# RWKV-7 recurrence of a two-layer trunk: loads spread over the pair, output gate at the pair's end, level halves alternating, Q and R moved in one matmul

## The chip, the cores and the metric

The kernel runs on one core of a Trainium2 chip. The metric is the device time of one execution in microseconds (us), lower is better. Engines: TensorE (PE; its weight loads are PEld), VectorE (DVE), ScalarE (ACT), GpSimd (POOL), and SyncE (SP), which issues the DMAs.

## What is computed

One inference step of a trunk of two layers: an RWKV-7 time mixer and a dilated attention layer, each followed by a gated convolutional feed-forward network. The change touches only the mixer's recurrence over 16 heads of width 64, on 1024 prompt tokens and 8 x 8 sampled ones:

```python
def step(S, inp):
    r_t, d_t, k_t, v_t, kk_t, a_t = inp
    sk = jnp.einsum('bhvk,bhk->bhv', S, kk_t)
    S = (S * d_t[:, :, None, :] - sk[..., None] * (kk_t * a_t)[:, :, None, :]
         + v_t[..., None] * k_t[:, :, None, :])
    return S, jnp.einsum('bhvk,bhk->bhv', S, r_t)
```

It is followed by a normalisation of each head (mean, variance), a bonus term, and the product with the output gate g = sigmoid(xg @ g1) @ g2.

## The kernel before

All of the change lies in `rwkv_core`. The heads are taken two at a time: eight pairs `i`, head 0 on partitions 0 to 63 and head 1 on 64 to 127. The tokens of a pair are 17 chunks of 64: 16 of the prompt and one (`SC`) with the 64 sampled tokens. Within a chunk the recurrence is solved in matrix form; between chunks a 64x64 state goes through 15 sequential **steps**, each two small matmuls on PE (`step`, L1287) and one multiply-add on DVE (L1028).

One pair is a fixed list of stages, written out by hand in `PIPE`, in two halves each (chunks 0 to 7, and 8 to 15 with `SC`). PE fills a pair of PSUM banks with a half (most stages through `chunks`, L1304), and DVE or ACT takes it out (`BY_ACT` says which). Three pairs of banks go round: a half waits until the one three places ahead of it in `PIPE` has been taken. In order:

- `at`, `kq`, `rb`, `rk`: per chunk the products of B and K with Q and with R, masked by DVE (`mask`, L1043 for a half, L1045 for `SC`). `sa`: the decay gates of the next pair (L1222; ACT L859).
- `bt`, `kt`, `vt`: transposes of B, K, V (a matmul with a constant), taken by ACT (`out`, L890 to L893). `bv`: a product.
- `ys` of the pair before (`y_states`, L1344; DVE `add_states`, L1054): the part of its output that needs the states. It waits for the last step.
- `t0`; then the levels l = 1 to 5 that invert a triangular matrix: `t` (masked by DVE, `level`, L1094), `z` (a transpose taken by ACT), `x` (an update by DVE, L1102). DVE takes `t0` with L1110.
- Among them lies work of the neighbour pairs: `g`, the output gate of the pair before, in two parts (PE L1230, L1231; ACT L864), one behind `t0` and one ahead of `x4`; `mean`, `kn`, key sums, variance sums.
- `qt`, `y5`, a small product W, `bonus` of the next pair (L1210; DVE L1001), `G`, `H`, a small product U (L1434), `E`, `N`, `RP`, `yl` (`y_local`, L1313), and the sampled states (`sample_states`, L1352).

The steps of the pair before are woven in: `CHAIN` numbers the halves of `at` to `bv`, and ahead of each half PE issues one step and DVE takes it. DVE also prepares the next pair: `decays` (a scan, L971, and L973), `keys` (L976, L978), `bonus_terms` and `inverse_norms` (L983, L988, L990), `unit_keys`, scale products (L1005, L1009, L1012), `scale_b` (L1017) and `scale_k` (L1020). The last one signals `ready`, on which PE starts the next pair.

SP fetches the 544 KB tiles K and R of the next pair at `ready` (L799), and V when `vt` is full; right behind V it issues the sampled start states (L830) and, when the steps are over, writes the end states (L832). ACT computes exp(LS) into EP and, later, exp(-LS) into EI (`powers`, L876 and L877; `inverse_powers`, L881), and squares (`squares`, L868; `deviations`, L897).

## Time and profile before

| | us |
|---|---|
| median of 3 runs | 4435.85 |
| range of the runs | 4432.25 to 4443.69 |
| profiled execution, its own time | 4442.33 |
| its span in the trace | 4440.5 |
| recurrence in it, from the first `ready` to its last work | about 525 to 1242 |

The profile is read as a page for the whole program, and as views of the trace: a timeline (start, duration, engine, line, operation, shapes, count; in brackets the idle time just before and what ended it), waits, groups of instructions by line, and stretches (windows) with busy time of each engine and the TensorE clock that was granted, as a share of full speed. Each float32 matmul has two records in the trace, so that a stage of 34 matmuls shows as x68.

### The profile page before, as it was taken

How to read it: one execution, taken by the hardware profiler on the slowest of the kernel's cores; microseconds unless marked ns; L12 is line 12 of the kernel's file. 1: busy time of each engine (PE TensorE's matmuls, PEld its weight loads, DVE VectorE, ACT ScalarE, POOL GpSimd, SP SyncE). 2: the span in 40 equal slices, each digit the busy share in tenths (PEclk: the TensorE clock that was granted, in tenths of full speed). 3: DMA queues.
4: the chain of work that ended last, by engine and by line, in shares of the span. 5: the costliest groups of instructions: out<-in, count | busy, mean ns of one | idle time of the engine just before them, and what ended most of it. 6: DMA issues, size and time to landing. Idle time of an engine off the chain costs nothing. (4 is left out here: it accounts for less than half of the span.)

```text
span 4440.5 us, 76233 instructions
## 1 busy us (share of the span) xinstructions
PE 4037.7 (91%) x34104; PEld 2632.7 (59%) x34104; DVE 1562.1 (35%) x2469; ACT 857.7 (19%) x2041; POOL 141.1 (3%) x137
## 2 busy tenths in 40 slices
PE   5999687877789999999997999999847999999998
PEld 2566466666656666665564666666525666666556
DVE  6100366666424333331112344445523433333001
ACT  1000233343212111110111222222212111111000
POOL 0000000000001000000000000000001000000001
PEclk8999899999989999999998999999968999999999
DMA  1122201100020111112231110111072111111323
GB/s 63 51 76 73 73 27 36 38 26 26 10 100 20 35 40 40 35 40 84 102 117 52 35 46 33 48 42 35 27 296 104 30 40 35 40 35 37 113 94 129
DMA packets 85442, 264.69 MB, mean 60 GB/s; under 512 B 37000, under 2 KB 43528, under 8 KB 76552
## 3 DMA queue, kind: packets, MB, share of 16 engines
q1 hardware_dynamic: 85128, 259.96, 16.9%
q8 instruction: 264, 4.33, 0.4%
q14 instruction: 50, 0.41, 0.0%
HBM read 224.34 MB, written 35.58 MB: 59 GB/s over the span
## 5 line engine op out<-in xcount | busy, mean ns | idle before, releaser
L280 PE MATMUL ps<-sb_h,sb_w 128*128 128x384 f32 (+1 forms) x4224 | 1289.8, 468 | 1.8 <-issue 1.8
L280 PEld LDWEIGHTS ps<-sb_h,sb_w 128*128 128x128 f32 x4224 | 801.7, 190 | 485.2 <-issue 2.8
L312 PE MATMUL ps<-sb_big,sb_w 128*128 128x384 f32 (+1 forms) x2112 | 646.6, 468 | 1.2 <-ACT sb_tmp L399 1.2
L1564 PE MATMUL ps<-sb_h,sb_w 128*128 128x384 f32 (+1 forms) x1728 | 574.3, 478 | 16.7 <-DMA sb_tmp<-c_amask 14.1
L312 PEld LDWEIGHTS ps<-sb_big,sb_w 128*128 128x128 f32 x2112 | 400.2, 190 | 241.6 <-ACT sb_tmp L399 2.2
L1564 PEld LDWEIGHTS ps<-sb_h,sb_w 128*128 128x128 f32 x1728 | 315.3, 191 | 197.6 <-issue 27.7
L487 DVE COPY sb_tmp<-sb_tmp 128x2 f32<-128x2 f32 x88 | 14.9, 169 | 760.9 <-ACT sb_tmp L399 760.8
L621 PE MATMUL ps<-sb_big,sb_w 128*128 128x384 f32 (+1 forms) x768 | 234.5, 468 | 0.0
L396 ACT ACTIVATE sb_tmp<-ps 128x384 f32<-128x384 f32 x176 | 86.3, 490 | 731.4 <-PE ps L280 731.4
L418 DVE TENSOR_TENSOR sb_tmp<-sb_tmp 128x384 f32<-128x384 f32 (+1 forms) x63 | 34.7, 552 | 526.8 <-ACT sb_tmp L344 525.1
L621 PEld LDWEIGHTS ps<-sb_big,sb_w 128*128 128x128 f32 x768 | 145.8, 190 | 88.5 <-issue 0.5
L355 ACT ACTIVATE sb_h<-ps 128x384 f32<-128x384 f32 (+1 forms) x72 | 34.0, 473 | 645.1 <-PE ps L312 598.6
L1728 DVE TENSOR_TENSOR sb_big<-ps,sb_big 128x384 f32<-128x384 f32 (+1 forms) x72 | 38.6, 536 | 308.8 <-PE ps L1573 308.8
L497 DVE SCALAR_TENSOR_TENSOR sb_big<-sb_tmp,sb_big 128x1024 f32<-128x1024 f32 (+1 forms) x176 | 138.1, 784 | 13.9 <-issue 0.9
L497 DVE SCALAR_TENSOR_TENSOR sb_w<-sb_tmp,sb_w 128x1024 f32<-128x1024 f32 (+1 forms) x176 | 138.1, 784 | 13.5 <-issue 0.4
L255 PE MATMUL ps<-sb_h,sb_big 128*128 128x384 f32 (+1 forms) x384 | 122.1, 478 | 9.5 <-DMA sb_big<-wo 9.5
L1685 ACT ACTIVATE sb_w<-sb_w,sb_tmp 128x128 f32<-128x128 f32 (+1 forms) x192 | 84.9, 443 | 235.7 <-DVE sb_tmp L1753 235.7
L1304 PE MATMUL ps<-sb_tmp,sb_big 64*64 64x64 f32 x4352 | 99.1, 226 | 33.4 <-DVE sb_w L1094 21.3
L621 PE MATMUL ps<-sb_x,sb_w 128*128 128x384 f32 (+1 forms) x384 | 117.2, 468 | 0.0
L1304 PE MATMUL ps<-sb_big 64*64 64x64 f32 x4288 | 94.0, 227 | 24.4 <-issue 11.6
L1304 PEld LDWEIGHTS ps<-sb_tmp,sb_big 64*64 64x64 f32 x4352 | 85.8, 137 | 37.9 <-DVE sb_w L1094 23.5
L255 PEld LDWEIGHTS ps<-sb_h,sb_big 128*128 128x128 f32 x384 | 73.6, 194 | 54.4 <-DMA sb_big<-wo 10.9
(259 smaller groups left out, 4054.0 us busy)
## 6 DMA issues: line engine op xcount, KB each, us to landing
sb_w<-wdown SPq DMA_DIRECT2D x46, 1408.0 KB, 6.1
sb_w<-wup SPq DMA_DIRECT2D x88, 512.0 KB, 3.5
sb_w<-wqkv SPq DMA_DIRECT2D x36, 512.0 KB, 3.5
sb_big<-kT SPq DMA_DIRECT2D x8, 2304.0 KB, 14.5
sb_big<-vc SPq DMA_DIRECT2D x8, 2304.0 KB, 15.8
rkv_scratch<-sb_w SPq DMA_DIRECT2D x24, 544.0 KB, 2.7
sb_w<-wrkv SPq DMA_DIRECT2D x24, 512.0 KB, 3.5
sb_x<-xT SPq DMA_DIRECT2D x2, 4352.0 KB, 17.7
```

What stands on the lines that cost most here:

```text
L255: mm = pe.matmul(m.ps[:, u % 6, 0:n], wot[:, k, c, :], src[:, c, t0:t0 + n], start=(c == 0), stop=(c == kt - 1))
L280: mm = pe.matmul(m.ps[:, 3 * q + b, 0:n], wt[f % 2][q][:, k, :], m.H[:, k, t0:t0 + n], start=(k == 0), stop=(k == KT - 1))
L312: mm = pe.matmul(m.ps[:, u % 6, 0:n], wdt[u % 2][:, f, :], hid[:, f, t0:t0 + n], start=(f == 0), stop=(f == FT - 1))
L355: act.activation(out[:, k, t0:t0 + n], m.ps[:, u % 6, 0:n], ACT.Copy)
L396: act.activation(row[:, 2 + t0:2 + t0 + w], ps, ACT.Copy).then_inc(padded, 1)
L418: dve.tensor_tensor(acc, acc, SQ[p][n][:, slot(n, b, k), 0:w], ALU.add).then_inc(summed[n], 1)
L497: ins = dve.scalar_tensor_tensor(out=out, in0=tap(j), scalar=cw(j), in1=out, op0=ALU.mult, op1=ALU.add)
L621: mm = pe.matmul(m.ps[:, 3 * s + b, 0:n], wt[s][:, k, :], mix[(j + 1) % 2][:, k, t0:t0 + n], start=(k == 0), stop=(k == KT - 1))
L1304: mm = pe.matmul(m.ps[o, bank, col0:col0 + C], lhs[r, c, :], rhs[r, c, :] if len(rhs.shape) == 3 else rhs[r], start=(q == 0), stop=(q == l ...
L1564: mm = pe.matmul(m.ps[:, ring(s, p), 0:w], wt[t][:, k, :], m.H[:, k, t0:t0 + w], start=(k == 0), stop=(k == KT - 1))
L1685: ins = act.activation(SM[n % 2][:, h, lo:2 * P], SM[n % 2][:, h, lo:2 * P], ACT.Exp, bias=nm[:, n, h:h + 1], accum_out=zz[:, n, h:h + 1])
L1728: dve.tensor_tensor(R[:, t0:t0 + w], m.ps[:, ring(s, p), 0:w], SIN[:, t0:t0 + w], ALU.mult).then_inc(ptd, 1)
```

## The change

1. **Q and R in one matmul.** `at`, `kq`, `rb`, `rk` become `bqr` (B with Q and R), `kqr` (K with Q and R) and `sqr` (all four products of `SC`). For a prompt chunk one matmul moves the 64 columns of Q and the 64 of R past the same weights; the operand is an access pattern over two rows of the tile. DVE still masks each product by itself, two per half.
2. **Steps.** There are five halves in place of eight at the start, so the 15 steps now spread over `bqr` to `t0`: the last two are ahead of the halves of `t0`. `ys` goes behind `t0`, on PE and on DVE.
3. **Levels.** PE runs `t` and `z` of a level as t half 0, z half 0, t half 1, z half 1, where it ran t, t, z, z.
4. **Output gate.** `g` is computed in its own pair: part 0 behind `H`, part 1 behind `N`, and ACT takes the parts around Us.
5. **ACT.** exp(-LS) is written over LS, right behind exp(LS) and ahead of `z1`; it was behind `qt`. The scale products read LS.
6. **Loads.** K stays at `ready`; R goes behind `t0`, V behind `x2`; the gate weights of the next pair behind `g` part 1.

```diff
-        PIPE += [(i, "at"), (i, "kq"), (i, "rb")] + gate[0] + [(i, "rk")] + gate[1] + [(i, "bt")] + gate[2] + [(i, "kt"), (i, "vt"), (i, "bv")]
-        PIPE += ([(i - 1, "ys")] if prev else []) + [(i, "t0")] + ([(i - 1, "g", 0)] if prev else []) + [(i, "t1"), (i, "z0")]
+        PIPE += [(i, "bqr"), (i, "kqr")] + gate[0] + [(i, "sqr", 0)] + gate[1] + [(i, "bt")] + gate[2] + [(i, "kt"), (i, "vt"), (i, "bv")]
+        PIPE += [(i, "t0")] + ([(i - 1, "ys")] if prev else [])
+        for l in range(1, 6):
+            PIPE += [(i, f"t{l}", 0), (i, f"z{l - 1}", 0), (i, f"t{l}", 1), (i, f"z{l - 1}", 1)]
...
+        PIPE += ([(i + 1, "bonus")] if ahead else []) + [(i, "G"), (i, "H"), (i, "g", 0), (i, "E"), (i, "N"), (i, "g", 1), (i, "RP"), (i, "yl")]
...
-                    if i >= 2:
-                        wait_full(sp, i - 2, "ys", 1)
-                    fetch(Rt[(i + 1) % 3], i + 1, ld_r[(i + 1) % 3])
...
-                if i < LAST:
-                    wait_full(sp, i, "vt", 1)
-                    fetch(V, 2 * PAIRS + i + 1, ld_v)
...
+                if i < LAST:
+                    wait_full(sp, i, "t0", 1)
+                    if i >= 2:
+                        wait_full(sp, i - 2, "ys", 1)
+                    fetch(Rt[(i + 1) % 3], i + 1, ld_r[(i + 1) % 3])
+                    wait_full(sp, i, "x2", 1)
+                    fetch(V, 2 * PAIRS + i + 1, ld_v)
+                    wait_full(sp, i, "g", 1)
+                    sp.dma_start(lg, a["lw2"][i + 1, :, 2:4, :]).then_inc(ld_g, 16)
...
+            def query_products(i, st, lhs):
+
+                a, b = sorted((ROWS[i % 3], 2 + i % 2))
+                both = m.X[:, a:b + 1:b - a, :]
                 for half in range(2):
+                    woven(i, st, half)
                     free(i, st, half)
+                    for c in range(8 * half, 8 * half + 8):
+                        for h in range(2):
+                            r, o = heads[h], side(h, c, "crossed")
+                            out = m.ps[o, 2 * PAIR[i, st, half] + c % 2, :].rearrange("p (n c s) -> p n c s", n=2, s=C)[:, :, c // 2 - 4 * half, :]
+                            mm = pe.matmul(out, lhs[r, c, :], both[r, :, c * C:(c + 1) * C], start=True, stop=True)
+                    mm.then_inc(full, 1)
...
+                from_one(i, "t0", Xc)
                 if i:
                     add_states(i - 1)
-                from_one(i, "t0", Xc)
...
-                if i:
-                    out_gate(i - 1, 0)
...
-                    chunks(i, f"t{l}", [(ATc, Xc)], "crossed", "plain", ready_t)
-                    chunks(i, f"z{l - 1}", [(Xc, two)], "crossed", "plain")
+                    for half in range(2):
+                        chunks(i, f"t{l}", [(ATc, Xc)], "crossed", "plain", ready_t, NCH, (half,))
+                        chunks(i, f"z{l - 1}", [(Xc, two)], "crossed", "plain", None, NCH, (half,))
...
+                out_gate(i, 0)
                 pe.wait_ge(sampw, i + 1)
...
                 chunks(i, "N", [(BTc, Gc), (KTc, VTc)], "crossed", "plain", lambda half: wait_taken(pe, i, "G", half), PC)
+                out_gate(i, 1)
```

The rows below show the written order of instructions; line numbers of the changed file are its own. The first place is PE's queue at the start of a pair, before, up to the second decay gate (L1287 is a step, L1222 a decay gate, L1304 a half of `rb` or `rk`; four halves of `at` and `kq` of the same form stand ahead):

```order
L1287 MATMUL ps<-sb_w,sb_big 64x64 x2
L1304 MATMUL ps<-sb_x,sb_big 64x64 x16
L1287 MATMUL ps<-sb_w,sb_big 64x64 x2
L1304 MATMUL ps<-sb_x,sb_big 64x64 x18
L1222 MATMUL ps<-sb_big,sb_tmp 64x384 x4
L1287 MATMUL ps<-sb_w,sb_big 64x64 x2
L1304 MATMUL ps<-sb_x,sb_big 64x64 x16
L1287 MATMUL ps<-sb_w,sb_big 64x64 x2
L1304 MATMUL ps<-sb_x,sb_big 64x64 x18
L1222 MATMUL ps<-sb_big,sb_tmp 64x384 x4
```

And the same place in the changed kernel (L1300 is a step, L1319 `query_products`, L1235 a decay gate, L1328 `sample_products`; two halves of the form of L1319 stand ahead):

```order
L1300 MATMUL ps<-sb_w,sb_big 64x64 x2
L1319 MATMUL ps<-sb_x,sb_big 64x2x64 x16
L1300 MATMUL ps<-sb_w,sb_big 64x64 x2
L1319 MATMUL ps<-sb_x,sb_big 64x2x64 x16
L1235 MATMUL ps<-sb_big,sb_tmp 64x384 x4
L1300 MATMUL ps<-sb_w,sb_big 64x64 x2
L1328 MATMUL ps<-sb_x,sb_big 64x64 x8
L1235 MATMUL ps<-sb_big,sb_tmp 64x384 x4
```

In all, eight halves with eight steps before them have become five groups with five steps.

The second place is DVE's queue in the middle of a pair. Before, the last seven steps stand together ahead of the scan of `decays` (L971), and `add_states` (L1054) ahead of `t0` (L1110):

```order
L1028 SCALAR_TENSOR_TENSOR sb_w<-ps,sb_tmp,sb_x 128x64 x6
L1028 SCALAR_TENSOR_TENSOR sb_tmp<-ps,sb_tmp,sb_x 128x64
L971 SCALAR_TENSOR_TENSOR sb_big<-sb_tmp,sb_big 128x1088
L973 TENSOR_TENSOR sb_big<-sb_big 128x1088
L1054 TENSOR_TENSOR sb_h<-sb_h,ps 128x2x4x64 x2
L1110 TENSOR_TENSOR sb_big<-sb_tmp,ps 128x2x4x64 x2
```

In the changed kernel (L1026 is a step, L969 and L971 `decays`, L1124 `t0`, L1066 `add_states`):

```order
L1026 SCALAR_TENSOR_TENSOR sb_w<-ps,sb_tmp,sb_x 128x64 x8
L969 SCALAR_TENSOR_TENSOR sb_big<-sb_tmp,sb_big 128x1088
L971 TENSOR_TENSOR sb_big<-sb_big 128x1088
L1026 SCALAR_TENSOR_TENSOR sb_w<-ps,sb_tmp,sb_x 128x64
L1124 TENSOR_TENSOR sb_big<-sb_tmp,ps 128x2x4x64
L1026 SCALAR_TENSOR_TENSOR sb_tmp<-ps,sb_tmp,sb_x 128x64
L1124 TENSOR_TENSOR sb_big<-sb_tmp,ps 128x2x4x64
```

Two of the steps have moved behind the scan and the subtraction.

The third place is PE's queue at the end of a pair, from `G` and `H` (x68) to the sampled states, in the changed kernel (L1243 and L1244 are the output gate, L1472 is U, L1354 `y_local`):

```order
L1345 MATMUL ps<-sb_w 64x64 x68
L1243 MATMUL ps<-sb_big,sb_tmp 128x384
L1244 MATMUL ps<-sb_big,sb_tmp 128x384
L1243 MATMUL ps<-sb_big,sb_tmp 128x384
L1244 MATMUL ps<-sb_big,sb_tmp 128x384
L1472 MATMUL ps<-sb_tmp,sb_w 64x64 x2
L1345 MATMUL ps<-sb_big,sb_w 64x64 x32
L1345 MATMUL ps<-sb_big 64x64 x64
L1243 MATMUL ps<-sb_big,sb_tmp 128x320
L1244 MATMUL ps<-sb_big,sb_tmp 128x320
L1345 MATMUL ps<-sb_big,sb_w 64x64 x32
```

The six gate matmuls stood behind `t0` and ahead of `x4` of the next pair.

## Rows read from the trace of the kernel before

**Rows 1.** The page: busy time, share of the span and instructions of each engine.
```profile
PE 4037.7 (91%) x34104; PEld 2632.7 (59%) x34104; DVE 1562.1 (35%) x2469; ACT 857.7 (19%) x2041; POOL 141.1 (3%) x137
```

**Rows 2.** Stretches from one ready to the next: length, busy, clock, DMA share, GB/s.
```profile
592.70:675.50 82.80, 68.45 (x2541) 55.56 (x2537) 57.55 (x97) 33.16 (x64) 5.64 (x4) 0.97 0.11 34
675.50:767.00 91.50, 72.48 (x2444) 56.54 (x2448) 57.50 (x97) 32.78 (x62) 5.68 (x4) 0.91 0.10 31
...
1027.20:1121.20 94.00, 72.60 (x2449) 57.32 (x2453) 57.73 (x97) 32.85 (x62) 5.68 (x4) 0.91 0.09 29
```

**Rows 3.** Waits of PE in 592.7 to 1121.2: total us, times, longest.
```profile
PE ps L1304 <- issue: 38.4, 42, 3.2
...
PE ps L1313 <- issue: 11.3, 8, 1.8
...
PE ps L1304 <- DVE sb_big L1102: 6.2, 20, 0.5
```

**Rows 4.** Timeline, start of pair 1, DVE: first mask, a step, first work behind.
```profile
597.89 0.69 DVE L1043 TENSOR_TENSOR sb_big<-ps,sb_tmp 128x512 f32<-128x512 f32 x1 [0.21 <-PE ps L1304]
598.50 0.28 DVE L1028 SCALAR_TENSOR_TENSOR sb_w<-ps,sb_tmp,sb_x 128x64 f32<-128x64 f32 x1
...
606.28 0.78 DVE L967 TENSOR_SCALAR sb_x<-sb_big,sb_tmp 128x1088 f32<-128x1088 f32 x1
```

**Rows 5.** Timeline, PE: a whole `x` stage, and a decay gate with its follower.
```profile
648.98 1.26 PE L1304 MATMUL ps<-sb_w 64*64 64x64 f32 x68
...
606.16 0.88 PE L1222 MATMUL ps<-sb_big,sb_tmp 64*64 64x384 f32 x8 [0.69 <-ACT sb_big L859]
606.83 0.27 PE L1287 MATMUL ps<-sb_w,sb_big 64*64 64x64 f32 x2
...
677.68 1.89 PE L1352 MATMUL ps<-sb_big 64*64 64x512 f32 x8
```

**Rows 6.** Timeline of pair 1 from the last step to level 1.
```profile
613.81 0.28 DVE L1028 SCALAR_TENSOR_TENSOR sb_tmp<-ps,sb_tmp,sb_x 128x64 f32<-128x64 f32 x1 [1.07 <-PE ps L1287]
614.01 2.42 DVE L971 TENSOR_TENSOR_SCAN sb_big<-sb_tmp,sb_big 128x1088 f32<-128x1088 f32 x1
...
617.71 1.28 DVE L1054 TENSOR_TENSOR sb_h<-sb_h,ps 128x512 f32<-128x512 f32 x2
...
619.89 0.91 PE L1230 MATMUL ps<-sb_big,sb_tmp 128*128 128x384 f32 x2
...
623.85 1.21 PE L1304 MATMUL ps<-sb_big 64*64 64x64 f32 x66
```

**Rows 7.** Timeline of PE at level 2 of pair 1.
```profile
634.61 1.07 PE L1304 MATMUL ps<-sb_tmp,sb_big 64*64 64x64 f32 x36 [2.65 <-DVE sb_w L1094]
```

**Rows 8.** Timeline, end of pair 1, PE and DVE.
```profile
664.84 1.85 PE L1304 MATMUL ps<-sb_w 64*64 64x64 f32 x104 [1.35 <-DVE sb_x L1001]
...
668.70 1.28 DVE L1110 TENSOR_TENSOR sb_big<-sb_tmp,ps 128x512 f32<-128x512 f32 x2
...
672.49 0.77 PE L1304 MATMUL ps<-sb_big,sb_w 64*64 64x64 f32 x31 [1.38 <-DVE sb_x L1180]
...
674.25 1.28 DVE L1020 TENSOR_TENSOR sb_big<-sb_big 128x1088 f32<-128x1088 f32 x1
```

**Rows 9.** Timeline of pair 2 behind `vt`: V is issued, PE stands.
```profile
696.65 0.33 SPq L799 DMA_DIRECT2D sb_big<-rkv_scratch  x1
...
704.27 3.25 PE L1304 MATMUL ps<-sb_tmp,sb_w 64*64 64x64 f32 x54 [3.15 <-issue]
```

**Rows 10.** Stretches of PE alone: length, busy, granted clock, DMA share, GB/s.
```profile
635.50:638.00 2.50, 2.50 (x56) 0.50 0.00 0
...
704.20:716.50 12.30, 12.23 (x134) 0.50 0.01 1
```

**Rows 11.** Timeline of PE behind the last pair: gate, then the first step.
```profile
1207.86 1.16 PE L1230 MATMUL ps<-sb_big,sb_tmp 128*128 128x384 f32 x2
...
1212.94 0.33 PE L1287 MATMUL ps<-sb_w,sb_big 64*64 64x64 f32 x4
```

More of the change, by code:

```diff
@@ L668, in rwkv_core @@
         TAKEN[u] = (who, counts[who])
-    CHAIN = {}
-    for n, st in enumerate(("at", "kq", "rb", "rk", "bt", "kt", "vt", "bv")):
-        CHAIN[st, 0], CHAIN[st, 1] = 2 * n + 1, 2 * n + 2
+    CHAIN = [(st, half) for st in ("bqr", "kqr", "sqr", "bt", "kt", "vt", "bv", "t0") for half in range(1 if st == "sqr" else 2)]
+    CHAIN = {u: n + 1 for n, u in enumerate(CHAIN)}
     STEPS = PC
@@ L879, in inverse_powers @@
             def inverse_powers(j):
-                wait_full(act, j, "bonus", 1)
-                act.activation(EI, LS, ACT.Exp, scale=DEC)
+                act.activation(LS, LS, ACT.Exp, scale=DEC)
                 act.drain()
@@ L935, in _ @@
                     powers(ahead)
+                    inverse_powers(ahead)
                 out(i, "z1", Yc)
@@ L1288, in step, with woven, sample_products, chunks @@
                 mm.then_inc(stp, 1)
-            def chunks(i, st, parts, source, target, before=None, last=NCH):
-                for half in range(2):
-                    if i and (st, half) in CHAIN and CHAIN[st, half] < PC:
-                        step(i - 1, CHAIN[st, half])
+            def woven(i, st, half):
+                if i and CHAIN[st, half] < PC:
+                    step(i - 1, CHAIN[st, half])
+            def query_products(i, st, lhs):
+                a, b = sorted((ROWS[i % 3], 2 + i % 2))
+                both = m.X[:, a:b + 1:b - a, :]
+                for half in range(2):
+                    woven(i, st, half)
+                    free(i, st, half)
+                    for c in range(8 * half, 8 * half + 8):
[4 more added lines that the diff above has]
+                    mm.then_inc(full, 1)
+            def sample_products(i, Qch, Rch):
+                woven(i, "sqr", 0)
+                free(i, "sqr", 0)
+                for n, (lhs, rhs) in enumerate(((Bc, Qch), (Kc, Qch), (Bc, Rch), (Kc, Rch))):
+                    for r in heads:
+                        mm = pe.matmul(m.ps[r, 2 * PAIR[i, "sqr", 0], n * C:(n + 1) * C], lhs[r, SC, :], rhs[r, SC, :], start=True, stop=True)
+                mm.then_inc(full, 1)
+            def chunks(i, st, parts, source, target, before=None, last=NCH, only=(0, 1)):
+                for half in only:
+                    if (st, half) in CHAIN:
+                        woven(i, st, half)
                     free(i, st, half)
@@ L1408, in _ @@
                         var_sums(i - 1)
-                    if l == 4 and i:
-                        out_gate(i - 1, 1)
                     if l < 5:
```

86 lines of the change are left out of this document (42 added, 44 removed).

## The prediction

> **What bounds the kernel now.** I read the page first. Its line of busy times says that PE is busy for 91% of the span [rows 1], but that is the whole program, mostly projections and feed-forward layers which the change leaves alone. What it touches is the recurrence, some 717 us from the first ready (about 525) to 1242. So I read its stretches from one ready to the next: pair 1 takes 82.8 us, pair 2 91.5, pair 6 94.0, and from 592.7 to 1121.2, six pairs, the mean is 88.1 [rows 2]. PE is busy for 68 to 73 us of these, DVE for 57.5: PE is the bound, with some 15 to 20 us of idle time per pair, and the clock granted is 0.91 to 0.97 of full speed. The reader is to see that the pairs have the same work and differ by 11 us; they differ by waits and by the clock.
>
> The waits of PE tell which [rows 3]. The largest is "issue", where the trace shows nothing that PE waits for: 38.4 us ahead of the chunk matmuls and 11.3 ahead of those of `yl`, together 49.7 us or 8.3 us per pair. The others are waits for DVE. The timelines then show where each of them lies; pair 1 is the least disturbed and serves as the template.
>
> **(a) Q and R in one matmul, fewer steps up front.** PE's price per record at 64 columns is 1.26 / 68 = 18.5 ns; a gate with 384 columns takes (606.83 - 606.16) / 8 = 84 ns [rows 5]. Between them on a straight line, 128 columns cost 31.6 ns. Before, four stages of 68 records take 5.0 us; now 64 matmuls, 128 records, take 4.0 us, and `sqr` 0.3 us or a little more. The bounds: 18.5 ns if the columns are hidden (2.4 us), and 53 ns if matmuls do not overlap at all, from the 512-column matmuls, (1.89 us less the tail of the last) over eight records, near 213 to 236 ns each, a quarter of it (6.8 us) [rows 5]. I take the straight line, since the gate uses all four quarters of the array as these do. But here PE runs with DVE, and DVE is the slower: from its first mask to the first work behind it takes 606.28 - 597.89 = 8.4 us; a mask's pitch is 598.50 - 597.89 = 0.61 us, and a step 0.28 [rows 4]. The same eight masks, four steps at a pitch of 0.20 and the four small masks at 0.13 (both estimates: duration less the 0.08 that neighbours overlap) make 6.2 us, so DVE gains 2.2 us; the first group arrives 0.4 us later, as it is wider. Of the steps, eight and not seven now stand between here and the scan, at some 0.7 us each (a half of 34 records, 0.63 us, and the step). Net -1.1 us per pair.
>
> **(b) Two steps and `t0` behind the scan; `ys` behind `t0`.** In pair 1 the scan begins at 614.01 and DVE takes up other work at 617.71, 3.7 us later [rows 6]. Before, no step stood behind it, and PE spent this time on the rest of `bv` and on `ys`. Now step 14's DVE part stands behind the scan: PE has half of `bv` and half of `t0` to do, some 1.3 us, and then waits about 2.4 us for it. Ahead of level 1 PE took 623.85 - 614.01 = 9.8 us before, with 3.4 us of the output gate in it (from 619.89, less the key sums of 0.6) [rows 6]. Now: 9.8 - 3.4 for the gate, + 2.4 for the new wait, - 0.8 for small waits that it swallows, makes 8.0, 1.8 us earlier. DVE gives half of it back, as `add_states` (1.28) and `keys` now stand behind `t0` and ahead of level 1. Net -0.9 us. This is the one place where the change opens a new wait.
>
> **(c) Levels.** With halves alternating, the second half of `t` has a `z` half between it and the `x` that it needs. That is worth what PE now waits there: 6.2 us in six pairs, 1.0 us per pair [rows 3]; I take 0.9. The long wait of 2.65 us at level 2 stays [rows 7]: there DVE is busy with `bonus_terms` and `inverse_norms`, whose order is not changed, and half 1 of `z` still needs the bank of half 0 of `t`. Gate part 1 goes, -1.5 us (both parts take 1212.94 - 1207.86 = 5.1 us, 4.9 at full clock [rows 11], less 3.4), but what it covered opens, +0.4. Net -2.0 us. Moving exp(-LS) ahead of `z1` gives ACT one more pass over the tile there, which the same 2.65 us wait covers; without that cover it would be on the path. At the end of the pair it frees ACT, but PE waits there for DVE, so nothing is gained.
>
> **(d) The gate at the end.** 4.9 us of PE work come in. DVE is busy without a break here up to `scale_k` (674.25) [rows 8], and PE has a wait of 1.38 us for it which the gate fills, and some 0.4 us of small ones. The 1.35 us wait for `bonus` is ahead of the gate and stays. DVE now gets `E` about 2 us late, so ready comes later as well, but PE has `yl` and the sampled states to do in that time. Net +3.1 us.
>
> (a) to (d): -1.1 - 0.9 - 2.0 + 3.1 = -0.9 us per pair. So the moves by themselves are nearly neutral; the rest hangs on the two terms below.
>
> **(e) Issue waits.** I take -2.1 us of 8.3 per pair: 0.4 as PE has 64 matmuls and weight loads fewer of some 1270 (5%); 0.8 as V no longer goes out at once with the state transfers. In pair 2 it does at 696.65, and PE then stands for 3.15 us [rows 9]; pair 6, the other one at a clock of 0.91 [rows 2], has a wait of the same length there, the rest shorter ones. 0.9 is half of the waits in `yl`, as the long gate matmuls give PE's queue time to fill. The bounds are 0 and -5.3.
>
> The Trainium skill, "Runtime: NRT & Kernel Launch", section on instruction fetch mechanics, has the sequencer fetch its instructions in blocks by DMA, with the crossing of a block mostly hidden. By that rule the term (e) would be nearly nil and the kernel some 15 us slower than I forecast. This trace, with 49.7 us, does not bear out "mostly hidden".
>
> **(f) Clock.** Behind the 3.15 us wait PE runs for 12.3 us at 0.50, the lower of its two levels [rows 10]: that costs 6.2 us, in two of six pairs, 2.0 us per pair. I let three quarters of it go, -1.5. But the new wait of (b) is about as long as the 2.65 us one, behind which the clock is 0.50 as well [rows 7, 10]; pair 1's mean of 0.97 [rows 2] leaves at most 82.8 x 0.06 = 5.0 us at half clock, so I take 3.5 us there, which cost 1.7, and charge it in six of ten pairs, +1.0. Net -0.5 us.
>
> **Sum.** -0.9 - 2.1 - 0.5 = -3.5 us per pair, for pairs 1 to 7 -24.5. Pair 0 has no steps and no foreign gate before: -1 for (a), (c) and (e) against (d). Behind the last pair the gate of 5.1 us goes [rows 11]. K's transfer at ready, R behind `t0` (some 6 us ahead of its use) and V behind `x2` are in time and cost nothing; if R were 6 us later, DVE would wait in `bonus_terms`, on the path. In all -30.6 us against the profiled execution's 4442.3, which makes 4411.7. That execution is 6.5 us above the median of the runs, so I predict 4405 us.
>
> **Rivals.** *The new wait drops the clock (slower).* The wait in (b) comes in every pair. If behind it PE goes at half clock for 12.3 us as in [rows 10], this costs 6.2 us per pair in place of the 1.0 above, and if the issue waits do not shrink either, a pair changes by -0.9 + 6.2 = +5.3, in all +31: 4467. With the gain of (e) it is 4452. It decides from some 11 us at half clock per pair on. For it: the 3.15 us wait. Against it: the wait of 2.65 us is followed by 5 us at most, as worked out in (f). Chance 0.09. The Trainium skill, "TensorE: Matmul & The Clock Gate", section on HAM oscillation, warns of just this: a loop in which PE idles at the same place each time can fall back to the slow clock each time. By that rule this rival holds; the trace agrees as to the fall, not as to its length.
>
> *Only moved (about no change).* Issue waits and clock stay, and the doubled matmul costs near its upper bound, so that PE gives back 1 us in (a). Then the pairs are even and the tail remains: -6 to -12 us, 4424 to 4430. For it: (a) to (d) is a sum of larger terms with both signs, and the issue waits ahead of `yl`, up to 1.8 us long [rows 3], begin ahead of K's load, not behind it. Chance 0.22.
>
> *Issue waits mostly go (more).* If they fall to 3 us per pair and the clock gains 2: -8.2 per pair, -63 us, 4373. For it: they sit where PE runs short matmuls densely, which the gate and the wider matmul break up. Chance 0.15. The forecast itself, 4390 to 4420, has 0.54.
>
> **Numbers.** A measurement of this kernel can tell 0.3%, 13 us, from no change. Faster by more: 0.54 + 0.15 = 0.69; within: 0.22; slower: 0.09. The range goes from the middle of the last case, 4378, to past the even case, 4438.
>
> **What would show it.** Pairs of some 84 to 85 us between one ready and the next; DVE's first stretch of 6 to 6.5 us from the first mask to the key work; a wait of PE of 2 to 2.5 us between the halves of `t0`; at level 2 still a wait near 2.6 us; issue waits of PE near 6 us per pair; no gate behind the last pair. I am wrong if the records of the wide matmul stand 50 ns apart, if the clock is at 0.50 for over 10 us behind `t0` in each pair, or if the issue waits are 8 us as before.

## The result, and the profile after

| | before | after |
|---|---|---|
| median of 8 runs each | 4436.6 | 4426.3 |
| range | 4432.25 to 4443.69 | 4417.94 to 4431.32 |
| profiled execution, its span | 4440.5 | 4422.6 |

The ratio is 0.9974 with a 95% interval of 0.9963 to 0.9985. The change gains 0.26%, some 10 to 11 us; the forecast was 31 us. The sign is right and the time lies in the wide range of 4378 to 4438, but it misses the 4390 to 4420 that had been given 0.54: the gain is a third of the forecast and just inside the 0.3% that had been called "no change".

The page: PE has 1024 records fewer (64 matmuls for each of eight pairs, two records each) and 22.7 us less busy time than in [rows 1].

```profile
PE 4015.0 (91%) x33080; PEld 2616.7 (59%) x33080; DVE 1565.0 (35%) x2469; ACT 849.4 (19%) x2034; POOL 139.5 (3%) x137
```

Stretches from one ready to the next (length; busy of PE, PEld, DVE, ACT, POOL; clock; DMA share; GB/s), of pairs 0, 1, 2 and 6. Against [rows 2] the pairs have become even: 91.50 and 94.00 are gone, but so is the 82.80 of pair 1, which I had taken as the template.

```profile
526.90:597.15 70.25, 57.29 (x2133) 47.57 (x2133) 44.85 (x70) 28.27 (x57) 5.21 (x4) 0.92 0.10 31
597.15:683.25 86.10, 69.22 (x2408) 55.38 (x2408) 58.03 (x96) 32.11 (x62) 5.20 (x4) 0.94 0.11 33
683.25:769.54 86.29, 69.30 (x2408) 56.33 (x2408) 58.22 (x96) 32.10 (x62) 5.21 (x4) 0.94 0.11 33
...
1026.83:1114.35 87.52, 70.04 (x2408) 56.51 (x2408) 58.21 (x96) 31.89 (x62) 5.20 (x4) 0.92 0.10 31
```

Waits of PE in 597.15 to 1114.35, pairs 1 to 6 (total us, times, longest). L1345 is `chunks`, L1300 a step, L1354 `y_local`. "issue" has fallen from 49.7 us [rows 3] to 30.8, but two waits for DVE stand above or beside it: that for the mask of a level (L1106; 17.3 us in the same view of before) and that for a step (L1026; 8.2 before).

```profile
PE ps L1345 <- DVE sb_w L1106: 27.9, 17, 3.0
PE ps L1345 <- issue: 24.1, 29, 1.9
PE ps L1300 <- DVE sb_w L1026: 23.3, 24, 2.6
PE ps L1345 <- DVE sb_x L999: 8.1, 6, 1.3
PE ps L1354 <- issue: 6.7, 6, 2.1
PE ps L1345 <- DVE sb_big L1114: 4.6, 15, 0.4
```

Timeline of pair 1, the places that the prediction named. DVE at the start (first mask, first work behind) and at the scan:

```profile
604.07 1.29 DVE L1050 TENSOR_TENSOR sb_big<-ps,sb_tmp 128x512 f32<-128x512 f32 x2 [0.62 <-PE ps L1319]
...
610.20 0.77 DVE L965 TENSOR_SCALAR sb_x<-sb_big,sb_tmp 128x1088 f32<-128x1088 f32 x1
...
619.78 2.41 DVE L969 TENSOR_TENSOR_SCAN sb_big<-sb_tmp,sb_big 128x1088 f32<-128x1088 f32 x1
```

PE in the same pair: half a stage of the wide matmul; the step between the halves of `t0`; level 1; levels 1 and 2 behind their masks; the second half of `z` at level 3; then the dense levels.

```profile
605.76 1.04 PE L1319 MATMUL ps<-sb_x,sb_big 64*64 64x128 f32 x30
...
623.81 0.33 PE L1300 MATMUL ps<-sb_w,sb_big 64*64 64x64 f32 x4 [2.43 <-DVE sb_w L1026]
...
627.77 0.69 PE L1345 MATMUL ps<-sb_big 64*64 64x64 f32 x32
...
630.70 0.80 PE L1345 MATMUL ps<-sb_tmp,sb_big 64*64 64x64 f32 x36 [1.19 <-DVE sb_w L1106]
...
639.88 1.19 PE L1345 MATMUL ps<-sb_tmp,sb_big 64*64 64x64 f32 x36 [3.03 <-DVE sb_w L1106]
...
646.58 0.69 PE L1345 MATMUL ps<-sb_tmp,sb_big 64*64 64x64 f32 x31 [0.31 <-issue]
...
650.62 0.39 PE L1345 MATMUL ps<-sb_big 64*64 64x64 f32 x11 [0.70 <-issue]
...
654.26 1.14 PE L1345 MATMUL ps<-sb_w 64*64 64x64 f32 x58 [0.91 <-issue]
...
658.32 0.64 PE L1345 MATMUL ps<-sb_big 64*64 64x64 f32 x29 [1.33 <-issue]
```

DVE's first stretch is 610.20 - 604.07 = 6.1 us (forecast 6.2). Level 1 begins 627.77 - 619.78 = 8.0 us behind the scan's start (forecast 8.0), behind a wait of 2.43 us (forecast 2.4). Level 2 waits 3.03 us, where it was 2.65 [rows 7]. What was read from the template came out as worked out; the sum did not.

**Where the time went.** I cut the recurrence at DVE's landmarks: ready, first step, scan, mask of level 1, `bonus_terms`, Ws, next ready. The table holds means over pairs 1 to 6, from windows and waits between these points; differences in the text are taken before rounding. "Work" is PE's busy time less the clock's loss; the loss is (1 - granted clock) x length. The figures are of one execution of each kernel. How far executions differ is seen in e1, e7 and g4 below, whose times are within their intervals those of the change: their pairs take 85.1, 86.3 and 85.4 us, their clock losses are 4.0, 5.7 and 4.8. So a mean per pair is good to about 1 us, and it is mostly the clock's share that moves.

| us per pair | length | work | clock loss | issue | waits for DVE | for ACT |
|---|---|---|---|---|---|---|
| before, all | 88.1 | 65.0 | 5.5 | 8.6 | 7.3 | 1.4 |
| after, all | 86.2 | 63.6 | 5.4 | 5.1 | 11.1 | 1.0 |
| before, levels (`bonus_terms` to Ws) | 30.9 | 22.6 | 2.3 | 2.1 | 3.8 | 0.0 |
| after, levels | 30.7 | 20.1 | 3.4 | 2.9 | 3.9 | 0.3 |

The other stretches, before and after: ready to first step 5.4, 4.7; to the scan 17.0, 16.4; to level 1 13.7, 10.6; to `bonus_terms` 6.0, 6.0; Ws to ready 15.0, 17.7. In the stretch to level 1, pairs 2 and 6 of before took 19.0 and 19.4 us and the other four 10.4 to 12.5; after, none is above 11.5. So of the 3.1 us of that gain 2.7 are the end of two disturbances, not of a pattern.

Waits and clock loss together are 22.7 us per pair before and 22.6 after. What the pairs gain, 1.9 us, is what PE has less to do (1.5) and little else: issue waits are 3.4 us less, waits for DVE 3.9 more. The whole: pair 0 goes from 67.7 to 70.3, pairs 1 to 6 from 528.4 to 517.1, what is behind them (pair 7 and the end) from 113.6 to 102.6. With the first ready 1.8 us later than before, that makes the 17.9 us between the two spans; the profiled execution of before was 6 us above its median, so the medians show 10.

### The profile page after: what moved, and what is told of

Read it like the earlier page. It is cut to its first block and busy times, and to the rows that moved or that the text cites. A ratio compares the mean times of both kernels' runs of the same rounds, so it can differ in the third digit from the quotient of the medians.

```text
span 4422.6 us, 74193 instructions
## 1 busy us (share of the span) xinstructions
PE 4015.0 (91%) x33080; PEld 2616.7 (59%) x33080; DVE 1565.0 (35%) x2469; ACT 849.4 (19%) x2034; POOL 139.5 (3%) x137
## 3 DMA queue, kind: packets, MB, share of 16 engines
q8 instruction: 256, 4.19, 0.4%
## 5 line engine op out<-in xcount | busy, mean ns | idle before, releaser
L396 ACT ACTIVATE sb_tmp<-ps 128x384 f32<-128x384 f32 x176 | 86.3, 490 | 731.4 <-PE ps L280 731.4
L1345 PE MATMUL ps<-sb_tmp,sb_big 64*64 64x64 f32 x4352 | 108.1, 236 | 46.7 <-DVE sb_w L1106 33.1
L255 PE MATMUL ps<-sb_h,sb_big 128*128 128x384 f32 (+1 forms) x384 | 121.3, 476 | 11.1 <-DMA sb_big<-wo 11.1
L1345 PEld LDWEIGHTS ps<-sb_tmp,sb_big 64*64 64x64 f32 x4352 | 93.6, 147 | 53.1 <-DVE sb_w L1106 35.8
L1345 PE MATMUL ps<-sb_big 64*64 64x64 f32 x4288 | 95.0, 226 | 22.0 <-issue 16.0
L1345 PE MATMUL ps<-sb_w 64*64 64x64 f32 x3808 | 89.4, 232 | 21.1 <-issue 9.6
```

The source lines that it names most:

```text
L255: mm = pe.matmul(m.ps[:, u % 6, 0:n], wot[:, k, c, :], src[:, c, t0:t0 + n], start=(c == 0), stop=(c == kt - 1))
L396: act.activation(row[:, 2 + t0:2 + t0 + w], ps, ACT.Copy).then_inc(padded, 1)
L1345: mm = pe.matmul(m.ps[o, bank, col0:col0 + C], lhs[r, c, :], rhs[r, c, :] if len(rhs.shape) == 3 else rhs[r], start=(q == 0), stop=(q == l ...
```

## The experiments

Each is compared with the kernel before on the same chip. Ratios, with 95% intervals, and medians; "per pair" is the mean of pairs 1 to 6 in the profiled execution.

| kernel | ratio | interval | median | per pair |
|---|---|---|---|---|
| the change | 0.9974 | 0.9963 to 0.9985 | 4426.3 | 86.2 |
| e1 R and V loaded where they were | 0.9973 | 0.9965 to 0.9982 | 4418.0 | 85.1 |
| e2 levels t, t, z, z again | 0.9995 | 0.9986 to 1.0004 | 4426.1 | 87.1 |
| e3 output gate where it was | 0.9997 | 0.9988 to 1.0006 | 4425.6 | 85.7 |
| e4 scan behind `t0` on DVE | 1.0035 | 1.0022 to 1.0048 | 4444.8 | 89.5 |
| e5 gate in the levels' waits | 0.9960 | 0.9946 to 0.9975 | 4423.5 | 85.4 |
| e6 e4 and e5 | 1.0015 | 1.0006 to 1.0025 | 4442.6 | 87.5 |
| e7 the change, tiny loads | 0.9957 | 0.9943 to 0.9971 | 4422.8 | 86.3 |
| e8 before, tiny loads | 0.9969 | 0.9958 to 0.9979 | 4425.4 | 84.0 |
| f1 Q and R in two matmuls | 1.0002 | 0.9993 to 1.0011 | 4435.5 | 87.1 |
| f2 64 idle waits per pair | 1.0059 | 1.0046 to 1.0073 | 4458.3 | 89.8 |
| f3 before, new loads | 0.9983 | 0.9973 to 0.9992 | 4428.3 | 86.4 |
| f4 e5, G and H in one matmul | 0.9953 | 0.9939 to 0.9966 | 4413.8 | 84.0 |
| g1 all steps ahead of the scan | 0.9969 | 0.9957 to 0.9981 | 4416.1 | 85.3 |
| g2 f4 and g1 | 0.9944 | 0.9929 to 0.9958 | 4405.1 | 82.3 |
| g3 g2, gate where it was | 0.9971 | 0.9959 to 0.9982 | 4417.1 | 83.8 |
| g4 idle waits beside long matmuls | 0.9972 | 0.9962 to 0.9983 | 4419.0 | 85.5 |

The kernel before had medians of 4430.6 (e1 to e4), 4438.0 (e5 to e8), 4433.6 (f1 to f4) and 4431.3 (g1 to g4); so ratios are to be compared, and medians only within such a group.

### Undoing one part each

**e1.** R's load goes back to ready, V's behind `vt`.

```diff
+                    fetch(Rt[(i + 1) % 3], i + 1, ld_r[(i + 1) % 3])
+                if i < LAST:
+                    wait_full(sp, i, "vt", 1)
+                    fetch(V, 2 * PAIRS + i + 1, ld_v)
-                    wait_full(sp, i, "t0", 1)
...
-                    fetch(Rt[(i + 1) % 3], i + 1, ld_r[(i + 1) % 3])
-                    wait_full(sp, i, "x2", 1)
-                    fetch(V, 2 * PAIRS + i + 1, ld_v)
```

> The changed kernel with only its loads put back: R at ready beside K, V behind vt beside the state transfers. Theory L (the transfers hold up PE's instruction queue, and setting them apart is what took the issue waits from 8.6 to 5.1 us per pair): issue waits return to about 8 us per pair, with a 3 us wait behind vt in some pairs, and the kernel is 15 to 25 us slower than the changed one, so 1.001 to 1.003 of before. Theory S (PE's instruction supply is short wherever small matmuls stand densely, whatever is transferred, and the wide matmuls and the gate at the end relieved it): issue waits stay at 5 to 6 us, time within 5 us of the changed kernel.

Measured 0.9973, as the change itself; issue waits 5.0 us per pair against 5.1, and no pair above 86.1. In the changed kernel it does not matter where the loads are, and its short issue waits do not need the new places. (Alone, in the kernel before, the same move does shorten them: f3.)

**e2.** The levels run t, t, z, z again.

```diff
-            PIPE += [(i, f"t{l}", 0), (i, f"z{l - 1}", 0), (i, f"t{l}", 1), (i, f"z{l - 1}", 1)]
+            PIPE += [(i, f"t{l}"), (i, f"z{l - 1}")]
...
+                    chunks(i, f"t{l}", [(ATc, Xc)], "crossed", "plain", ready_t)
+                    chunks(i, f"z{l - 1}", [(Xc, two)], "crossed", "plain")
```

> The changed kernel with t, t, z, z in place of t, z, t, z. My forecast put the alternation at -0.9 us per pair, so undoing it costs +6 us. Rival: the levels are held by DVE and by issue waits, and alternation is worth nothing, 0 to 2 us; the stretch from bonus_terms to the product Ws stays at 30.7 us.

Measured 0.9995, 8 us more than e1 in the same group. Alternation is worth some 8 us, 1.1 us per pair, where term (c) had 0.9. The number fits better than its reason: the waits for the update `x` that alternation was to remove (L1102 before; L1114 and L1116 here) come back only in part, with 7.3 us in six pairs against 5.6 in e1; the rest of the difference lies in the clock's loss, issue waits and PE's time.

**e3.** The output gate goes back: part 0 ahead of `t1`, part 1 ahead of `x4` of the next pair.

```diff
+                if i:
+                    out_gate(i - 1, 0)
+                    if l == 4 and i:
+                        out_gate(i - 1, 1)
...
-                out_gate(i, 0)
...
-                out_gate(i, 1)
```

> The changed kernel with the output gate as before: part 0 of the pair before behind ys, part 1 ahead of x4. Stretches: end of pair 17.7 back to 15.0 (-2.7 us); from the scan to level 1, 10.6, +2.5 as part 0 covers only some of the wait; levels 30.7. If gate part 1 hid other waits there (which is why the removal brought 0.2 and not 2.0 us), the levels grow by under 0.7 us although 1.5 us of work return. Sum -0.5 to +0.5 us per pair: within 5 us of the changed kernel. If instead the levels grow by 1.5 to 2 us, the time is some 10 us above the changed kernel.

Measured 0.9997, 7.6 us more than e1. The pairs do not show where: they are 514.4 us in e3 and 510.8 in e1, pair 0 is 68.2 against 71.1, and what is behind the pairs is 109.7 against 102.8. So nearly all of it, 6.9 us, lies behind the last pair, where the gate stands again; the other two nearly cancel. The levels tell the rest, in stretches of PE in pairs 1, 4 and 5 (length, busy, clock), first of the changed kernel:

```profile
635.79:665.77 29.98, 22.41 (x912) 0.94 0.08 22
...
892.34:922.71 30.37, 23.36 (x912) 0.89 0.08 23
977.63:1009.57 31.94, 24.72 (x912) 0.84 0.08 22
```

and of e3:

```profile
633.49:662.96 29.47, 23.73 (x916) 0.94 0.09 27
...
892.83:923.22 30.39, 23.59 (x916) 0.94 0.09 27
977.10:1006.10 29.00, 23.52 (x916) 0.94 0.10 28
```

The other three pairs, 2, 3 and 6, go the other way or stand even: 30.3, 31.3 and 30.3 us in the change, 31.1, 31.7 and 30.2 in e3. Over all six, the levels take 30.3 us with gate part 1 in them and 30.7 without it, though PE then has 1.7 us less to do (20.1 against 21.8). Without it issue waits are 2.9 against 2.2 us and the clock's loss 3.4 against 2.0. One execution could mislead here, but the traces of e1, e7, f1, g1 and g4 have the same levels as the change: they take 30.3 to 30.8 us, with 2.6 to 3.3 us of issue waits and a clock loss of 2.3 to 3.4. None is more than 0.1 us shorter than e3's. So part 1 had been free in the levels, within a few tenths of a us.

### A wait less on the path: e4, e5, e6

**e4** moves `decays`, with its scan, behind `t0` on DVE, so that the last steps need not wait for it.

```diff
+                from_one(i, "t0", Xc)
...
-                from_one(i, "t0", Xc)
```

> The changed kernel with the scan of decays behind t0 instead of ahead of the last two steps. The 2.4 us wait of PE between the halves of t0 goes; a wait for DVE at level 1 grows from 1.2 to about 3 us. If the new wait cost what it is long, level 1 starts 1.5 to 2 us earlier and the kernel gains 10 to 14 us against the changed one. Rival: DVE is the bound from the steps to level 1 in either order, its work there is the same 8 to 9 us, and the time moves by under 4 us.

Measured 1.0035, 27 us more than e1: the expected gain is a loss. The timeline of its pair 1, PE:

```profile
630.48 0.69 PE L1345 MATMUL ps<-sb_tmp,sb_big 64*64 64x64 f32 x32 [2.12 <-DVE sb_h L1066]
...
633.75 1.33 PE L1345 MATMUL ps<-sb_tmp,sb_big 64*64 64x64 f32 x36 [1.87 <-DVE sb_w L1106]
635.02 3.92 PE L1223 MATMUL ps<-sb_h,sb_w 128*128 128x384 f32 x6
```

The wait was not taken away but moved behind `ys`, and split: 2.12 us, then 1.87. Behind them the six matmuls of L1223 take 3.92 us; in e5, behind waits of 2.63 and 1.21 us that are 5.5 us apart, they take 2.10:

```profile
618.50 0.33 PE L1309 MATMUL ps<-sb_w,sb_big 64*64 64x64 f32 x4 [2.63 <-DVE sb_w L1035]
...
625.21 0.80 PE L1354 MATMUL ps<-sb_tmp,sb_big 64*64 64x64 f32 x36 [1.21 <-DVE sb_w L1115]
625.94 2.10 PE L1232 MATMUL ps<-sb_h,sb_w 128*128 128x384 f32 x6
```

The granted clock of these 5.10 us in e4 (length, busy, clock) is its lower level, 1.2 of 2.4 GHz:

```profile
633.75:638.85 5.10, 5.10 (x42) 0.51 0.01 3
```

The clock's loss between level 1 and `bonus_terms` is 2.6 us per pair where it was nothing; it is there in each of the six pairs, with 1.7 to 3.4 us. In all it is 7.7 us per pair against 5.4 in the change and 4.0 in e1, and these 3.7 us make most of the 4.4 by which the pairs of e4 are longer than those of e1. The Trainium skill, "TensorE: Matmul & The Clock Gate", section on HAM oscillation, describes a PE that idles at the same place in each round and loses its clock there each time; this trace agrees, at 2.6 us per pair. It is the mechanism of my slower rival, but here it took two waits with 1.4 us of work between them: around the single wait of 2.43 us of the changed kernel, 0.6 us per pair is lost up to level 1 and nothing from there to `bonus_terms`.

**e5** fills the levels' waits instead: gate part 0 of the pair before ahead of `t2`, part 1 ahead of `t4`.

```diff
+                    if l in (2, 4) and i:
+                        out_gate(i - 1, l // 2 - 1)
...
-                out_gate(i, 0)
...
-                out_gate(i, 1)
```

> The changed kernel with the output gate of the pair before moved once more: part 0 (3.4 us) between x1 and t2, where PE waits 3.0 us for DVE's bonus_terms and inverse_norms, part 1 (1.5 us) between x3 and t4, where DVE takes a reciprocal. End of pair 17.7 back to 15.0; the wait at level 2 goes and with it part of the clock loss of 3.4 us in this stretch; the stretch grows by 0 to 1.5 us. Expected -1.5 to -2.5 us per pair, 10 to 18 us faster than the changed kernel. Rival: PE is short of work time, not of order, and every move of the gate costs its 4.9 us somewhere: the same time within 4 us.

Measured 0.9960; not told apart from the change. Waits of PE in its pairs 1 to 6, 593.8 to 1106.3 (L1354 is `chunks`, L1309 a step, L1363 `y_local`):

```profile
PE ps L1354 <- issue: 35.0, 32, 2.9
PE ps L1309 <- DVE sb_w L1035: 23.5, 23, 2.6
PE ps L1363 <- issue: 11.8, 7, 1.9
PE ps L1354 <- DVE sb_x L1008: 8.1, 6, 1.3
PE ps L1354 <- DVE sb_w L1115: 7.4, 6, 1.5
```

The wait for the mask of a level falls from 27.9 us to 7.4, and issue over all lines rises from 30.8 to 51.4: waits for DVE cost 3.2 us per pair less, issue 3.4 more. But they are not exchanged at one place. In the levels, DVE's waits fall by 3.3, the clock's loss by 2.6, and issue takes 1.2, so that 5.4 us of work more make the levels only 0.8 longer. The other 2.2 us of issue waits stand where the gate has left, at the end of the pair (+1.3), and at the start of the next (+1.0). The second half of `z` at level 2 now begins without a wait, and PE next stands in the same half at level 3:

```profile
634.39 0.80 PE L1354 MATMUL ps<-sb_tmp,sb_big 64*64 64x64 f32 x36
...
639.51 0.36 PE L1354 MATMUL ps<-sb_tmp,sb_big 64*64 64x64 f32 x8
642.62 0.68 PE L1354 MATMUL ps<-sb_tmp,sb_big 64*64 64x64 f32 x27 [2.75 <-issue]
```

PE runs from 625.8 to 639.9 with one break of 0.5 us, and then stands 2.75 us for nothing that the trace names. The changed kernel stood 3.03 us for DVE one level earlier, and only 0.31 us for issue in this half. So in this pair an issue wait has grown where PE came to it without a pause; in five of the six pairs one of 1.1 to 2.9 us stands at level 3, where in the change pair 1 has 0.31. This fits an issue side that falls behind while PE runs and catches up while PE stands, but no run isolates it.

**e6** puts e4's edit on e5: with the gaps filled, does the scan's new place pay?

> The kernel of e5 with the scan of decays behind t0 too. If both effects are there and independent: the sum of the two, some 20 to 30 us faster than the changed kernel. If both only hand PE's wait on to DVE: as e5.

Measured 1.0015, 19 us above e5. It does not. The clock's loss between level 1 and `bonus_terms` is 2.8 us per pair here, again in each of the six pairs, where e5 has none.

### The loads: e7, e8, f3

e7 and e8 fetch 8 of the 1088 columns of K, R and V for all pairs but the first, in the changed kernel and in that before; the rest of the tiles keeps old data.

```diff
-                sp.dma_start(dst, scratch[n]).then_inc(signal, 16)
+                w = T if n % PAIRS == 0 else 8
+                sp.dma_start(dst[:, 0:w], scratch[n][:, 0:w]).then_inc(signal, 16)
```

> The changed kernel with 8 of 1088 columns loaded of K, R and V for all pairs but the first (the rest of each tile keeps old data, so the values are not those of the reference; the work is the same). Theory L: issue waits fall from 5.1 to under 2 us per pair, 20 us faster. Theory S: they stay at 4 to 5.5 us and the time within 5 us of the changed kernel.

> The kernel before with the same small loads (8 of 1088 columns of K, R and V for all pairs but the first). Theory L: issue waits fall from 8.6 to 3 us per pair or less, the waits of 3.2 us behind vt are gone, 25 to 40 us faster than before. Theory S: only the bursts behind vt go (about 1 us per pair and the slow clock behind them, 2 us), 7 us of issue waits stay, 10 to 20 us faster.

f3 is the kernel before with the change's places for the loads (the diff of e1 the other way).

> The kernel before with only its loads moved: R behind t0, V behind x2. The small loads made the kernel before 0.3% faster, by 14 us, with no burst wait behind vt; the changed kernel does not care where its loads are. If the burst of V with the state transfers was the cost, this has the same gain as the small loads: 0.996 to 0.998 of before, clock loss 3 us per pair. If any 544 KB transfer costs as much wherever it is: no change.

e7 measured 0.9957, by the ratios some 7.5 us less than the change, with intervals that overlap, and issue waits of 5.1 us per pair as with full loads. e8 measured 0.9969: in the kernel before, transfers cost 14 us, and pairs 1 to 6 fall from 528.4 to 503.8 us in the profile; of the 4.1 us per pair the clock's loss makes 2.7, issue waits (8.6 to 7.2) 1.4. The 24.6 us between the two traces are more than the 14 of the medians, as the traced execution of before was a long one. f3 measured 0.9983: moved loads alone bring 7.5 us to the kernel before, just short of what had been expected, with issue waits of 7.1 us and the stretch from the scan to level 1 at 11.0 us in place of 13.7. The clock's loss stays at 5.5 us, where 3 had been expected. Neither trace has a pair above 12.2 us in that stretch, so the disturbance behind `vt`, [rows 9] and [rows 10], goes with the transfers; but it was in two pairs of the only execution of before that was traced, and that V beside the state transfers makes it was not tested by itself. In the change the same move brings nothing (e1); that the other edits already break the disturbance up is argued.

### The width, the steps, and the best version: f1, g1, f4, g2, g3

**f1** issues Q and R apart, at the same places and into the same banks.

```diff
-                            mm = pe.matmul(out, lhs[r, c, :], both[r, :, c * C:(c + 1) * C], start=True, stop=True)
+                            for n in range(2):
+                                mm = pe.matmul(out[:, n, :], lhs[r, c, :], both[r, n, c * C:(c + 1) * C], start=True, stop=True)
```

> The changed kernel, in which the wide matmul over Q and R of a chunk is issued as two of 64 columns each, into the same places; stages, steps, masks and all orders stay. 64 matmuls more per pair, which are 256 instructions, since each float32 matmul is two weight loads and two matmuls in the trace: one block of instructions (16 KB) more. By PE's own time (measured 26.7 ns for a record of 128 columns, 18.5 for one of 64) it costs 1.3 us per pair, and DVE hides most of that: under 5 us in all. Theory S (PE is held by the supply of instruction blocks, some 3.6 us each in dense stretches): 2 to 3.5 us per pair, 15 to 28 us in all, part of it as issue waits elsewhere.

Measured 1.0002, so the wide matmul is worth 0.28%, some 12 us: the stretch to the scan grows by 1.35 us, with 1.2 more of work and 0.9 of issue waits, against 0.7 less of clock loss and waits for DVE.

**g1** puts all fifteen steps ahead of the scan again (two extra places in the list), and `ys` ahead of `t0`.

```diff
+    CHAIN = [(st, half) for st in ("bqr", "kqr", "sqr", "more1", "bt", "more2", "kt", "vt", "bv")
+             for half in range(1 if st in ("sqr", "more1", "more2") else 2)]
```

> The changed kernel with all 15 steps ahead of the scan (two extra steps stand alone, ahead of the decay gates 1 and 2), and ys and add_states ahead of t0 as before. If the step behind the scan is what the change lost (a wait of 2.1 us per pair for DVE in the stretch from the scan to level 1, and slow clock behind it): that stretch 10.6 to 8.5 to 9.5 us, the one before it +0.5, and in all 8 to 20 us faster than the changed kernel, 0.993 to 0.9955 of before. Rival (the parts overlap: each undo costs because the others are there, and PE's instruction supply takes what DVE's wait gives): the wait goes and issue waits grow, time within 4 us of the changed kernel, 0.9965 to 0.9985.

Measured 0.9969. The wait for a step behind the scan goes (2.1 us per pair to 0.1), and the stretch to level 1 shrinks by 1.5 us, but the one ahead of the scan grows by 0.9, as DVE's chain now ends later, and issue waits grow by 1.0. So by the ratios the two late steps cost some 2 us in all, which the intervals cannot tell from nothing, and not the missing 20.

**f4** is e5 with G and H in one matmul past the same Y, as the change does with Q and R; products of the sampled chunk that nobody reads are left out.

```diff
-                chunks(i, "G", [(Yc, BVc)], "plain", "crossed",
...
-                chunks(i, "H", [(Yc, QTc)], "plain", "crossed", lambda half: wait_taken(pe, i, "qt", half))
+                both = m.w[:, 0:2 * T].rearrange("p (n t) -> p n t", n=2)
...
+                            mm = pe.matmul(dst, Yc[r, c, :], both[r, :, c * C:(c + 1) * C], start=True, stop=True)
```

> The kernel of e5 with G and H in one matmul per chunk too (BV and QT past the same Y), and without the products of the sampled chunk that nothing reads. 36 matmuls fewer per pair, 144 instructions, more than half a block. Theory S: -1 to -2 us per pair against e5, so 0.993 to 0.995 of before. Rival (the end of the pair is held by DVE's chain of 15 us and PE's time there is hidden): as e5, 0.996.

**g2** is f4 and g1 together, **g3** the same with the gate in its old places (ahead of `t1` and of `x4`).

> The kernel of f4 (gate in the gaps of levels 2 and 4, G and H in one matmul) with the steps ahead of the scan as in g1. If both add up: 0.990 to 0.993 of before. Rival: as f4, 0.995, since f4 has the same period within 1 us as its instruction blocks allow.

> As g2, with the gate where it was before: part 0 behind t0 where DVE still does add_states and keys, part 1 ahead of x4. Part 0 now has a wait to fill there, but the wait at level 2 comes back (3 us, with slow clock behind it): between g2 and 3 us per pair above it, 0.993 to 0.998.

f4 measured 0.9953, g2 0.9944 (median 4405.1), g3 0.9971. f4 cannot be told from e5, though at the end of the pair its issue waits fall from 1.8 to 0.1 us; there PE then waits for DVE, 3.2 us in place of 1.9. g2 falls short of the 0.990 to 0.993 that it would have if both effects added up. It is the fastest kernel: 25 us below the one before. Its interval ends at 0.9958, where that of the change begins at 0.9963. Its waits of PE in pairs 1 to 6 (L1363 is `chunks`, L1318 a step, L1372 `y_local`):

```profile
PE ps L1363 <- issue: 25.0, 26, 3.2
PE ps L1318 <- DVE sb_w L1041: 18.6, 24, 1.9
PE ps L1363 <- DVE sb_w L1121: 7.8, 7, 1.7
...
PE ps L1372 <- issue: 5.1, 5, 1.5
```

Issue is at 32.0 us over all lines, near the change's 30.8, and the wait for the mask of a level is at 7.8 us in place of 27.9: here filling it did pay. The clock's loss is 2.0 us per pair, the least of all kernels. g3 shows that 0.27% of the gain comes from where the gate stands.

### What are the issue waits? f2, g4

A theory of the supply of instructions: PE's instructions come in blocks of 256, and dense short matmuls use a block up sooner than the next arrives. Both runs add instructions that do nothing, waits on a semaphore that has long been reached: f2 64 each at two places, g4 24 each at four places with long matmuls.

```diff
+                        for _ in range(24):
+                            pe.wait_ge(consts, 9 * 16)
```

> The changed kernel with 64 waits on a semaphore that has long been reached in PE's queue at two places where PE stands for DVE anyway (between the halves of t0, and ahead of the second half of z at level 2): 128 instructions per pair more, half a block, no work. Theory S: issue waits grow elsewhere by 1 to 2 us per pair, 8 to 14 us in all. Rival: what counts is PE's time for matmuls, and these waits are hidden: under 3 us in all.

> The changed kernel with 24 extra waits on a semaphore long reached behind each of mean, bonus, gate part 0 and the sampled states, where PE has 2 to 3.4 us of long matmuls under way: 96 instructions per pair, 0.37 of a block. Theory S: 1 to 1.5 us per pair more, as issue waits in the dense stretches behind, 7 to 11 us in all, 0.999 to 1.000 of before. If the extra instructions are only hidden work: as the changed kernel, 0.9974.

f2 measured 1.0059, but cannot tell: only half of the added instructions are in the trace (512, or 64 per pair), and these take time themselves. The row ahead of which 32 of them stand:

```profile
626.56 0.48 PE L1300 MATMUL ps<-sb_w,sb_big 64*64 64x64 f32 x4 [2.89 <-issue]
```

That is some 90 ns each (2.89 / 32), if all of them ran in this wait. g4 measured 0.9972, no effect; with 45 instructions per pair, 0.18 of a block, it was too weak to show one. The theory stays open. What the profile shows is that the packets on the queue that carries instructions go with the number of PE's matmuls. Of the kernel before and of f1:

```profile
q8 instruction: 264, 4.33, 0.4%
```

of the change:

```profile
q8 instruction: 256, 4.19, 0.4%
```

and of g2:

```profile
q8 instruction: 251, 4.11, 0.4%
```

1024 matmul records more or fewer, and as many of weight loads, are 8 packets. The Trainium skill, "Runtime: NRT & Kernel Launch", section on instruction fetch mechanics, gives blocks of 16 KiB, or 256 instructions, and 4.19 MB in 256 packets agree (16.4 KB each). That page has the fetch hidden behind execution. If the issue waits are fetches, 8.6 us per pair before and 5.1 after are not hidden; but that they are fetches is argued here, not shown.

## Why the prediction was too large

By its own steps, per pair:

- **(a) Q and R**: the wide record stands at a pitch of (1.04 - 0.27) / 29 = 27 ns (0.27 is the duration of one), forecast 31.6; DVE's first stretch is 6.1 us, forecast 6.2. From ready to the scan the pair gains 1.3 us, forecast 1.1. f1 values the width at 12 us in all, more than the 1.1 us x 8 of the term.
- **(b) Steps, `t0`**: the numbers for PE were met (8.0 us, 2.43 us); from the scan to `bonus_terms` pair 1 gains 0.5 us, forecast 0.9. By g1 the late steps cost some 2 us in all.
- **(c) Levels: "Net -2.0 us" is the step that failed.** It measured -0.2 (30.9 to 30.7). PE does have 2.4 us less to do there. But issue waits rose by 0.8, the clock's loss by 1.1, waits for ACT and DVE by 0.4. The part of the term that was wrong is the gate's: taking part 1 out was to give 1.5 us and to open waits of 0.4; it gave nothing, since e3, with part 1 put back, has no longer levels. Alternation kept its worth (e2), though the waits for `x` fell by only 0.4 us per pair, not by 0.9. The clock's 1.1 us is the least certain: over all traces, levels as before take 30.9, 30.6 (e8) and 31.6 (f3), and levels as in the change 30.3 to 30.8, so the term is -0.6 by their means, with issue waits 0.9 higher. Either way 1.4 to 1.8 us per pair, 10 to 13 us of the missing 20, stand here. Some 8 more are no step of the sum: the two traced executions lie 17.9 us apart and the medians 10.
- **(d) Gate at the end**: the stretch grew by 2.75 us, forecast 3.1. The 1.38 us wait of [rows 8] that the gate was to fill was there in two pairs of six only, 0.4 us per pair; the end's issue waits fell by 1.5 instead. Here the number was right for another reason.
- **(e) Issue**: -3.4 us, forecast -2.1, within the bounds; ahead of `yl` it was 0.8, forecast 0.9. But waits for DVE rose by 3.9, where the terms had them stay about even (2.4 opened and 0.9 given back in (b), 0.4 uncovered in (c); 0.8, 0.9 and 1.8 taken away in (b), (c) and (d)). Of the rise 2.1 is the wait in (b) and 1.2 stands between level 1 and `bonus_terms`, both near the forecast; 0.7 stands at the steps ahead of the scan, which had no term; and the 1.8 at the end of the pair that the gate was to take away fell by only 0.3. That the two kinds of wait depend on each other, PE catching up on issue while it stands for DVE, fits e5 (3.2 against 3.4) and g1 (0.9 against 1.0), but no run isolates it.
- **(f) Clock**: -0.1, forecast -0.5. Behind the scan the loss fell by 1.6 us, as the disturbances went, but it rose by 1.1 in the levels and 0.7 ahead of the scan. e1's execution loses 4.0 us in place of 5.4 with only the loads elsewhere, so this term cannot be judged to better than 1 us.
- **Pair 0 and the end**: pair 0 got 2.6 us longer, forecast 1 shorter: it has the gate to do (part of (d)) with no cover to lose. The end is 11.0 us shorter; forecast were 3.5 for pair 7 and 5.1.

The rival "only moved" had the right size, 4424 to 4430, with a wrong reason: it had issue waits and clock stay, and the doubled matmul dear. The issue waits fell, the matmul was cheap, and waits for DVE rose by as much. The slower rival did not come, and e4 shows what it would have taken.

One thing more: taken back singly, the width costs 12 us, the alternation 8, the gate's place 8, in all 28, nearly the 31 forecast; yet all of them together bring 10. Each part is worth something where the others are present, and they do not add up from the kernel before. Some other part may also cost what these bring: exp(-LS) ahead of `z1` (part 5) was never taken back by itself. What the width or alternation alone would bring to the kernel before was not run either.

## What to carry to other kernels

Before taking work off a stretch, ask what else ends its waits: in a stretch where the engine already stands for two different reasons, the work taken out can come back as waiting, as with gate part 1 here, and it can be better to put long operations from elsewhere into the gap (g2). Price a term from the mean over all rounds, not from the least disturbed one; a wait that stands in one round can be missing in four of six. Trace more than one execution before pricing what stands in only some rounds. And do not sum two kinds of waits of one engine as independent without a run that shows it.
